# 20 of 24 adaLN chunks made inside retention, four inside the first norm

**Profiler page.** The page is one execution under the profiler, slowest core; times in us unless marked ns, Lnnn a source line. Parts: engine busy times, 40 slices in busy tenths (PEclk is TensorE's granted clock), DMA queues, the critical chain, the costliest instruction groups (busy, mean ns, idle before and its releaser), DMA issues. The chain is left out here.

```text
span 3582.0 us, 43728 instructions
## 1 busy us (share of the span) xinstructions
PE 3009.7 (84%) x15207; PEld 2295.4 (64%) x15207; DVE 2092.8 (58%) x2149; ACT 1657.4 (46%) x1764; POOL 928.3 (26%) x754
## 2 busy tenths in 40 slices
PE   7869999999979759999999941878878599999992
PEld 2269696988948527877777731434445387777781
DVE  6741323232132448988888867242234598888886
ACT  5432222222221107878888731113321388778781
POOL 0000000000000053466665610012300434666540
PEclk9979999999989689999999975888987799999996
DMA  9732021111042319999999964100012599999995
GB/s 323 251 137 71 30 60 47 54 48 53 13 145 84 117 59 357 401 373 380 389 387 382 389 278 201 50 5 0 0 53 87 191 383 362 365 369 375 354 355 229
DMA packets 193033, 735.20 MB, mean 205 GB/s; under 512 B 35030, under 2 KB 73128, under 8 KB 133416
## 3 DMA queue, kind: packets, MB, share of 16 engines
q1 hardware_dynamic: 144732, 641.42, 47.8%
q0 software_dynamic: 44032, 84.06, 6.1%
q10 hardware_dynamic: 4176, 8.39, 0.6%
HBM read 711.32 MB, written 89.52 MB: 224 GB/s over the span
## 5 line engine op out<-in xcount | busy, mean ns | idle before, releaser
L1325 DVE TENSOR_TENSOR gu_lo<-raw_gu,gu_hi 128x2048 fp32r<-128x2048 f32 x288 | 659.8, 2292 | 118.7 <-ACT gu_hi L1267 116.8
L1267 ACT ACTIVATE gu_hi<-raw_gu 128x2048 fp32r<-128x2048 f32 x288 | 551.9, 1917 | 263.4 <-DMA raw_gu<-in_exp_w_gu 263.1
L80 PE MATMUL bank<-gu_hi,xT_hi 128*128 128x512 f32 x1152 | 469.0, 407 | 6.1 <-DVE gu_lo L1325 6.1
L82 PE MATMUL bank<-gu_hi,xT_lo 128*128 128x512 f32 x1152 | 456.8, 397 | 0.0
L81 PE MATMUL bank<-gu_lo,xT_hi 128*128 128x512 f32 x1152 | 455.7, 396 | 0.0
L80 PE MATMUL bank<-w_hi,hT_hi 128*128 128x256 f32 x1536 | 438.3, 285 | 17.2 <-issue 10.1
L82 PE MATMUL bank<-w_hi,hT_lo 128*128 128x256 f32 x1536 | 434.1, 283 | 0.0
L81 PE MATMUL bank<-w_lo,hT_hi 128*128 128x256 f32 x1536 | 431.0, 281 | 0.0
L1162 POOL DMA_INDIRECT rows<-h,from_row x144 | 327.7, 2276 | 122.5 <-POOL from_row L1159 120.8
L1329 DVE TENSOR_TENSOR down_lo<-raw_down,down_hi 128x2048 fp32r<-128x2048 f32 x144 | 330.1, 2292 | 38.7 <-ACT down_hi L1271 25.5
L879 POOL MEMSET nowhere<- 128x224 uint32 (+1 forms) x2 | 0.5, 270 | 1351.2 <-POOLq L192 1351.2
(11 more groups left out here) (272 smaller groups left out, 5321.2 us busy)
## 6 DMA issues: line engine op xcount, KB each, us to landing
raw_gu<-in_exp_w_gu SPq DMA_DIRECT2D x288, 1024.0 KB, 15.3
raw_down<-in_exp_w_down SPq DMA_DIRECT2D x144, 1024.0 KB, 14.9
ring<-in_ada_w SPq DMA_DIRECT2D x24, 2048.0 KB, 9.8
picked<-y SPq DMA_DIRECT2D x20, 2048.0 KB, 15.2
w<-in_ret_w_in SPq DMA_DIRECT2D x32, 1024.0 KB, 5.8
raw_wo<-in_ret_w_o SPq DMA_DIRECT2D x8, 1024.0 KB, 5.0
raw_oT<-oT SPq DMA_DIRECT2D x4, 1536.0 KB, 7.8
h<-h SPq DMA_DIRECT2D x10, 512.0 KB, 2.6
```

The source lines that it names most:

```text
L80: pe.matmul(out, hi, w_hi, start=first, stop=False)
L82: return pe.matmul(out, lo, w_hi, start=False, stop=final)
L1267: act.activation(gu_hi[:, j, s * HK:(s + 1) * HK], raw_gu[:, j, s], ACT.Copy).then_inc(gu_hi_ready[s], 1)
L1325: dve.tensor_tensor(gu_lo[:, j, at], raw_gu[:, j, s], gu_hi[:, j, at].bitcast(F32), ALU.subtract).then_inc(gu_ready[s], 1)
```

**Old kernel.**

| | before |
|---|---|
| time, median of 3 | 3577.58 us |
| profiled execution: time / span | 3583.97 / 3582.0 us |
| mean granted TensorE clock | 0.919 |
| PE busy | 3009.7 us (84%) |
| DVE busy | 2092.8 us (58%) |
| ACT busy | 1657.4 us (46%) |
| POOL busy | 928.3 us (26%) |
| DMA | 735.20 MB, mean 205 GB/s |

**Computes.**

```python
for i in range(DEPTH):
    mod_l = (jax.nn.silu(c) @ ada_w[i] + ada_b[i])[:, None, :]          # ada_w[i]: 1024 x 6144
    mod_c = (jax.nn.silu(c_ctx) @ ada_w[i] + ada_b[i])[None, None, :]
    sh_ml, sc_ml, g_ml, sh_fl, sc_fl, g_fl = jnp.split(mod_l, 6, axis=-1)
    ...
    h_l = modulate(rmsnorm(x, norm_mix[i]), sh_ml, sc_ml)               # h * (1 + scale) + shift
    h_c = modulate(rmsnorm(ctx, norm_mix[i]), sh_mc, sc_mc)
    ...                                                                 # mixer i on h_l and h_c
    x = x + g_ml * out_l
    f_l_in = modulate(rmsnorm(x, norm_ffn[i]), sh_fl, sc_fl)
    ...                                                                 # experts
```

**Change tried.**

`conditioning` is gone. `first_norm` loads the four chunks that the first norm needs, multiplies them on PE in plain float32, and spreads the rows over the partitions by a product with a selection matrix. Retention makes the other 20 chunks, five per head: in the pieces 2 to 6 of DVE's program, 16 operations of 128 x 512 weigh the chunk's rows by the input and sum them into two partial sums; in the pieces 3 to 7 PE sums the partitions with two products, DVE adds the bias, and POOL writes the rows to DRAM. A chunk's weights come in four quarters of 512 KB through two buffers. To make room, the table `rel` is no longer kept but loaded into `decay` once a head, and `oT` holds two tiles, each written out by itself.

```diff
+OPENING = 2 * D
+CHUNKS = [(0, n) for n in range(OPENING, 6 * D, NC)] + [(1, n) for n in range(0, 6 * D, NC)]
+
+
+def first_norm(k, ident, silu, norm_w, x_sb, x_dram, hT, hT_lo, prefetch):
...
+            for n, c in enumerate(order):
+                sp.dma_start(ada[:, c], w[:, :, c * NC:(c + 1) * NC]).then_inc(ada_in[c], 16)
+                if n == 0:
+                    sp.dma_start(rows[:], a["ada_b"][0, 0:OPENING].partition_broadcast(2)).then_inc(bias_in, 16)
+                    sp.dma_start(gain[:], norm_w.partition_broadcast(P)).then_inc(gain_in, 16)
+                    sp.dma_start(x_sb[:, 0:TC], x_dram[0].rearrange("b (t p) d -> p (b t) d", p=P)).then_inc(x_in[0], 16)
+                if n == 1:
+                    sp.dma_start(x_sb[:, TC:T], x_dram[1].rearrange("b (t p) d -> p (b t) d", p=P)).then_inc(x_in[1], 16)
+            for dst, src in prefetch:
+                sp.dma_start(dst, src).then_inc(prefetched, 16)
+            sp.wait_ge(prefetched, 16 * len(prefetch))
...
+            pe.wait_ge(silu_ready, 1)
+            for c in order:
+                pe.wait_ge(ada_in[c], 16)
+                for kk in range(KD):
+                    mm = pe.matmul(bank[0:2, c], silu[:, kk, :], ada[:, c, kk], start=(kk == 0), stop=(kk == KD - 1))
+                mm.then_inc(product, 1)
+            pe.wait_ge(select_ready, 2)
+            for n, c in enumerate(order):
+                pe.wait_ge(rows_ready, n + 1 if c >= 2 else 4)
+                for s in range(2):
+                    out = bank[:, 4 + 2 * s + c - 2] if c >= 2 else bank[:, 2 * s + c]
+                    mm = pe.matmul(out, select[:, s], rows[:, c * NC:(c + 1) * NC], start=True, stop=True)
+                mm.then_inc(scale_spread if c >= 2 else shift_spread, 1)
...
+            for half in range(2):
+                act.wait_ge(shift_spread, half + 1)
+                for s in range(2):
+                    act.activation(shift[:, s, half * NC:(half + 1) * NC], bank[:, 2 * s + half], ACT.Copy).then_inc(shift_ready, 1)
...
+            for n, c in enumerate(order[0:2]):
+                dve.wait_ge(product, n + 1)
+                dve.tensor_tensor(rows[:, c * NC:(c + 1) * NC], bank[0:2, c], rows[:, c * NC:(c + 1) * NC], ALU.add).then_inc(rows_ready, 1)
+            dve.wait_ge(squares, T)
+            dve.tensor_scalar(mse[:], ms[:], 1.0 / D, EPS, ALU.mult, ALU.add).then_inc(ms_ready, 1)
+            for n, c in enumerate(order[2:4]):
+                dve.wait_ge(product, n + 3)
+                dve.tensor_tensor(rows[:, c * NC:(c + 1) * NC], bank[0:2, c], rows[:, c * NC:(c + 1) * NC], ALU.add).then_inc(rows_ready, 1)
+            dve.wait_ge(root_ready, 1)
+            dve.reciprocal(rinv[:], root[:]).then_inc(rinv_ready, 1)
+            dve.wait_ge(gain_in, 16)
+            for half in range(2):
+                dve.wait_ge(scale_spread, half + 1)
+                at = slice(half * NC, (half + 1) * NC)
+                for s in range(2):
+                    dve.scalar_tensor_tensor(scale[:, s, at], bank[:, 4 + 2 * s + half], 1.0, gain[:, at], ALU.add, ALU.mult).then_inc(scale_ready, 1)
+            dve.wait_ge(rinv_ready, 1)
+            dve.wait_ge(scale_ready, 4)
...
+        PER_HEAD = len(CHUNKS) // H
+        FIRST = 2
+        QUARTERS = 4
+        OPS = KD * 2
...
+            def load_ada(c):
+                layer, col = CHUNKS[c]
+                w = a["ada_w"][layer].rearrange("(p k) n -> p k n", k=KD)
+                for q in range(QUARTERS):
+                    n = QUARTERS * c + q
+                    if n >= 2:
+                        sp.wait_ge(ada_step, OPS // QUARTERS * (n - 1))
+                    sp.dma_start(ada[:, q % 2], w[:, 2 * q:2 * q + 2, col:col + NC]).then_inc(ada_in[q % 2], 16)
+
+            for h in range(H):
+                for piece in range(2 if h == 0 else 0, PIECES):
                     load(h, piece)
-            sp.wait_ge(oT_out, 16 * (H + T))
+                    if piece >= FIRST + 3:
+                        load_ada(PER_HEAD * h + piece - FIRST - 3)
+                    elif piece < 2:
+                        load_ada(PER_HEAD * h - 2 + piece)
+            for c in range(len(CHUNKS) - 2, len(CHUNKS)):
+                load_ada(c)
+
+        @block.gpsimd
+        def _(pool):
+            for c, (layer, col) in enumerate(CHUNKS):
+                if c % PER_HEAD == 0:
+                    h = c // PER_HEAD
+                    if h:
+                        pool.wait_ge(probs_ready, T * h + 1)
+                    pool.dma_start(decay[:], k.c["ret_rel"].rearrange("p (s n) -> p s n", s=2)).then_inc(rel_in, 16)
+                if c:
+                    pool.wait_ge(mod_out, 16 * c)
+                pool.dma_start(mod_rows[:], a["ada_b"][layer, col:col + NC].partition_broadcast(2)).then_inc(bias_in, 16)
+                pool.wait_ge(mod_ready, c + 2)
+                pool.dma_start(mod_dram[:, layer, col:col + NC], mod_rows[:]).then_inc(mod_out, 16)
+            pool.wait_ge(mod_out, 16 * len(CHUNKS))
...
+            def sum_partitions(h, piece):
+                c = PER_HEAD * h + piece - FIRST - 1
+                pe.wait_ge(ada_step, OPS * (c + 1))
+                pe.wait_ge(mod_ready, c + 1)
+                for s in range(2):
+                    mm = pe.matmul(bank[0:2, 0], select[:, s], partial[:, s], start=(s == 0), stop=(s == 1))
+                mm.then_inc(summed, 1)
+
+            pe.wait_ge(select_ready, 4)
...
                             if m == 0:
                                 turn_qk(h, QU - 1)
+                            if piece > FIRST and t == 1:
+                                sum_partitions(h, piece)
                 pe.wait_ge(qkT_ready, QU * (h + 1))
                 pe.wait_ge(vg_read, VG * (h + 1))
                 pe.wait_ge(qk_read, QU * (h + 1))
+                pe.wait_ge(mod_ready, PER_HEAD * (h + 1) + 1)
                 scores(h, 0)
...
-                            act.wait_ge(probs_ready, T * h + 1)
-                            act.activation(decay[:, s], rel[:, s], ACT.Exp, scale=lg[:, s, bass.ds(h, 1)]).then_inc(table_ready, 1)
+                            act.wait_ge(rel_in, 16 * (h + 1))
+                            act.activation(decay[:, s], decay[:, s], ACT.Exp, scale=lg[:, s, bass.ds(h, 1)]).then_inc(table_ready, 1)
...
                 def copy_oT(i):
                     act.wait_ge(o_turned, T * h + i + 1 + 1)
-                    if i == 0:
-                        act.wait_ge(oT_out, 16 * (h + 1))
-                    act.activation(oT[:, :, i * P:(i + 1) * P], turn_ps[i % 2].rearrange("p (d n) -> p d n", d=4),
-                                   ACT.Copy).then_inc(oT_ready, 1)
+                    act.wait_ge(oT_out[i % 2], 16 * (T // 2 * h + i // 2 + 1))
+                    act.activation(oT[:, i % 2], turn_ps[i % 2].rearrange("p (d n) -> p d n", d=4), ACT.Copy).then_inc(oT_ready, 1)
 
                 def write_out(i):
                     act.wait_ge(oT_ready, T * h + i + 1 + 1)
-                    at = slice(i * P, (i + 1) * P)
-                    act.dma_start(oT_dram[h][:, :, at], oT[:, :, at]).then_inc(oT_out, 16)
+                    act.dma_start(oT_dram[bass.ds(h, 1)].rearrange("o p d n -> p (o d) n")[:, :, i * P:(i + 1) * P],
+                                  oT[:, i % 2]).then_inc(oT_out[i % 2], 16)
 
                 for i in range(T):
...
+            def weigh_ada(h, piece):
+                c = PER_HEAD * h + piece - FIRST
+                dve.wait_ge(summed, c + 1)
+                for q in range(QUARTERS):
+                    dve.wait_ge(ada_in[q % 2], 16 * (QUARTERS // 2 * c + q // 2 + 1))
+                    for kk in range(2 * q, 2 * q + 2):
+                        for s in range(2):
+                            n = OPS * c + 2 * kk + s
+                            if kk == 0:
+                                dve.tensor_scalar(partial[:, s], ada[:, q % 2, kk % 2], silu[:, kk, s:s + 1], None, ALU.mult).then_inc(ada_step, 1)
+                            else:
+                                dve.wait_ge(ada_step, n - 1)
+                                dve.scalar_tensor_tensor(partial[:, s], ada[:, q % 2, kk % 2], silu[:, kk, s:s + 1], partial[:, s],
+                                                         ALU.mult, ALU.add).then_inc(ada_step, 1)
+
+            def add_bias(h, piece):
+                c = PER_HEAD * h + piece - FIRST - 1
+                dve.wait_ge(bias_in, 16 * (c + 1))
+                dve.wait_ge(summed, c + 2)
+                dve.tensor_tensor(mod_rows[:], bank[0:2, 0], mod_rows[:], ALU.add).then_inc(mod_ready, 1)
...
                     if 1 <= piece < PIECES - 2 or (piece == PIECES - 2 and more):
                         split(piece % 2, PIECES * h + piece + 2)
+                    if piece > FIRST:
+                        add_bias(h, piece)
+                    if FIRST <= piece < FIRST + PER_HEAD:
+                        weigh_ada(h, piece)
...
-        conditioning(k, mod_dram)
```

(142 more changed lines are left out.)

**After the run.** New time over old: 1.0453, so slower.

The kernel with the change takes 3743.95 us (median of 4 runs, 3739.53 to 3745.93), against 3579.51 us before (4 runs): a ratio of 1.0453, 95% interval 1.0433 to 1.0473. It is 164 us slower; 102 us slower were forecast, and 3735 was the top of the range.

The account below looks back on a forecast made before the run. PE was taken to bound retention's projections (87.00 of 87 us busy). 3577.6 less 141 at the start plus 247 for 19 stalls of 13 us gave 3684, stated as 3680 us; range 3620 to 3735, slower 0.84.

Parts of the forecast that it names:

- The start saves 141 us: Kernel start: without the serial adaLN stage, the first norm's tile loop begins near 51 us instead of 192.58, removing about 141.
- A stall is 9.8 us: Retention's projections: PE wants the sum at about 284, DVE's partial sums end near 293 to 294; about 9.8 us, 19 times.
- late quarters: Retention's weight loads: each chunk has a buffer for only two of four quarters; arriving late, they make the time about 3720 us.
- The two products are 1.2 us: PE in retention: each stall brings two products over the partial sums, about 1.2 us.
- The clock costs 2 us a stall: PE in retention: each stall lets the clock fall, worth about 2 us; without this part the time is about 3645.
- a stall costs 13 us: Retention: standing still about 9.8 us, products about 1.2 and clock about 2; 19 x 13 = 247 us added.
- the sum's 3684: Whole kernel: 3577.6 before, less 141 at the start, plus 247 in retention; given as 3680 us.
- The way to the other side: Retention: partial sums of 0.3 us each make stalls 4 us without clock fall, about 3535 us; faster by over 0.2% 0.13.

**Why the direction was right and the size was not.**

The change was forecast to be slower, at 3680 us, and it is, at 3744. What was said of its mechanism holds: retention's DVE has idle time, but its partial sums stand behind a weight split that waits for ACT, and ACT waits for PE to finish the piece; PE asks for their sum after two of the next piece's six tiles, and stands still. **That wait is the main cause: 208.1 us in 19 waits, 10.95 us each.** With PE's question moved to the piece's end, and nothing else, the kernel took 3496 us, 248 less than with the change and 82 less than before it; with PE left as it was and DVE's sums put ahead of its split (their loads a piece earlier), 3493 us. That the added DVE operations, products or transfers by themselves cost these 248 us, the rival, is thereby out: they are all there in both. What they do cost by themselves is the 41.0 us below.

Retention became 299.5 us longer, 1090.2 instead of 790.7. By the runs this splits as follows: 208.1 is the wait. Another 41.0 went when PE was let ask later (1090.2 to 841.1 us, less the wait): the low clock after each wait, 2.2 us a time. 41.0 is what the chunks then still cost (841.1, against 800.1 with none): nearly all of it the products, 20 times 1.88 us at the full clock. 9.4 us remain without any chunk.

The steps of the prediction, each against its measure:

- The start saves 141 us: it saved 133. The weights were taken to land by 41 us, with 10 us behind that for the last product, the spreading and the shift copies, so that the tile loop begins at 51. It began at 55.12, and its first shift waited until 60.66. The products in plain float32 were what took longer: the last two chunks kept PE busy for 15.25 us, from 34.79 to 50.04, and the spreading for 9.46 us more, in a stretch with a granted clock of 0.69.
- A stall is 9.8 us: it was 10.95. The partial sums of the first chunk took 11.82 us (150.65 to 162.47), where 9.5 to 11 had been taken. Their operations alone fit that: 0.88 us for the first two and 0.68 for each of the other 14 (0.62 had been taken) are 10.4. What had been left out of the stall is the waiting for weight quarters, 26.7 us in 23 waits, 1.3 us a chunk: the third and fourth can be asked for only as one of the two buffers comes free, and a quarter lands 3.9 us after its issue (median). The forecast had named late quarters as a possibility, at 3720 us, and put them at nothing in its sum. In four of five chunks a bias add of 0.6 us stands ahead of the sums too.
- The two products are 1.2 us: at the full clock they are 1.88 us; with what else the chunks bring besides the waits it is 2.16 a stall (841.1 less 800.1, over 19). They had been priced without a row of a plain float32 product of their width.
- The clock costs 2 us a stall: 2.16 (1090.2 less 841.1 less 208.1, over 19), right. With the products left out and every wait kept, where retention took 1055.5 us, 207.9 of them waiting, it comes to 2.5 (1055.5 less 207.9 less the 800.1 without chunks, over 19).
- So a stall costs 13 us in the forecast and 15.3 by the runs (208.1, 41.0 and 41.0 over 19). 2.3 us in 19 stalls are 43 us; with the front's 8 and the 9.4 of the slower tiles, which the sum did not have, that is 60 us more than it allowed, and by the median times, 3744 against the sum's 3684, it is 60. In the profiled executions the difference is 155.8 us against the sum's 106, so 50 more: there the rest of the program, whose work did not change, was 10.5 us shorter. That the 60 is met so closely by the medians is in part luck. The steps that failed are two terms of the sum: the length of the stall, mostly by the waits for weight quarters, and the price of the products, by about one microsecond each, nineteen times over.

The way to the other side (partial sums of 0.3 us each) did not open: an operation with two tensor inputs lasts 744 ns, only the first two of a chunk, with one tensor input, 468. The Trainium skill, VectorE: DVE Perf Modes, section "Mode 2×_2P — use both read ports for one tensor", says that a float32 operation with a single tensor source can read through both ports at twice the rate, and one with two sources cannot; the trace agrees that the first is faster, 468 and 744 ns for 128 x 512, a factor of 1.6 for the whole operation and not of two.

Of the clock, rows show 1.00 ahead of a wait and 0.50 at its end. PE restarts at 162.52 with the two products, and its instructions come at half rate until about 167.2; in the run with the products left out it restarts at 159.08 with projections, at half rate until 164.4. In the run without the products the projections took over the slow time, which is why leaving out 3.57 us a chunk brought only 34.7 us in all. The Trainium skill, TensorE: Matmul & The Clock Gate, section "HAM oscillation — how this bites in real kernels", describes a kernel whose short bursts of work between waits each start on the low clock, so that the price is paid with every burst; this case agrees: in all 19 the median record of the products lasted 1.03 us or more, against 0.59 in the one chunk without a wait.

**What to carry to other kernels.**

An engine that is busy for 12 of 87 us is not free for 11 us more at any place: what counts is how early in its fixed order the new work can begin, and how soon another engine asks for it. Write both times down from the rows (here 4.5 us and 5.8 us into a piece, with nearly 12 us of work to be done before the question can be answered) before placing the question; one condition moved from the second to the sixth tile turned a loss of 4.5% into a gain of 2.3%. Where an operation's operands are plain float32, price its products by a row of the same type, and at the clock that it will find after the wait ahead of it.

**What the runs showed of the hardware.**

- A product of 128 x 2 by 128 x 512 in plain float32 takes 0.94 us at the full clock (1.88 us for two), and 0.88 where eight follow each other in the new first norm (first row; two records are one product). The rounded ones of the same width, in the start of the kernel before, follow each other every 0.23 us (last two rows).

```profile
24.26 7.03 PE L143 MATMUL bank<-ada,silu 128*2 128x512 f32 x16 [1.70 <-DMA ada<-in_ada_w]
```

```profile
28.17 0.39 PE L81 MATMUL acc<-ada_lo,silu_hi 128*2 128x512 f32 x1
28.40 0.40 PE L82 MATMUL acc<-ada_hi,silu_lo 128*2 128x512 f32 x1
```

The Trainium skill, FP8 and Floating Point Precision, section "TensorE Precision Notes", counts four passes through the array for true float32; four times 0.23 is 0.92, so the trace agrees.
- After waits of about 11 us PE restarted at half rate. It was seen at full rate again 4.7 us after the restart at 162.52, and 5.3 us after the one at 159.08 in the kernel without the products; from restart to restart this differs, with 3.3 us after the one at 789.27 and 6.0 us after the one at 1069.23. The mean price was 2.2 us a restart.
- The granted clock also fell without a wait ahead of it: in the new first norm, with PE busy from 34.79 to 59.44 us, in the end on products over two partitions, it was 1.00 from 52 to 54 us and 0.50 from 56 to 58.
- Leaving out part of a computation changed the work of a later stage: with only the bias in the modulation rows, the experts had 256 weight splits instead of 288, and some 130 us went there. An ablation has to be read in its own stretch.
- The projections ran at 2.88 us a tile in every kernel with the change, with and without chunks, and at 2.83 before; the cause is open.
